# Hybrid decoder step on eight cores: constants of the mixing from two queues, x split between the copies and weights requested ahead of the split in the second projection, state stores on another queue

## What was changed

- project_in, GpSimd: the load of the raw weights of chunk c + 1 is issued ahead of the split of chunk c instead of behind it.
- project_in, copies: of the x tiles taken from scratch, only the first two are split ahead; tile n + 2 is split just ahead of copy n. SyncE issues their loads in the same loop, ahead of its wait for copy n.
- time_mix: four of the seven parameter rows stay on SyncE's queue, now without the wait for the zeroed tile; the table of constants, w2, a2 and the other three go to ScalarE's queue. The rows have a semaphore of their own.
- time_mix: the stores of both states are issued by ScalarE at the end of its steps, and not by SyncE ahead of the last y store.
- window_attention: the masks are loaded between the first keys and the first values, and not first.

```diff
--- before.py
+++ after.py
@@ -181,6 +181,10 @@
                 if c >= RAW and RAW == 1:
                     load(c)
 
+                if few is not None and c and RAW <= c + 1 < len(chunks):
+                    if c - 1 in thin_at:
+                        pool.wait_ge(s["tile_done"], thin_at[c - 1] + 1)
+                    load(c + 1)
                 if c:
                     cw, b = chunk_w[c], c % SLOTS
                     pool.wait_ge(s[f"w_loaded{b}"], 16 * sum(len(w) for w, _ in chunks[b:c + 1:SLOTS]))
@@ -196,10 +200,6 @@
                     g.tensor_tensor(low, raw, high.bitcast(FP32), ALU.subtract).then_inc(s["w_split"], 1)
                 if few is None and RAW > 1 and c + RAW < len(chunks):
                     load(c + RAW)
-                if few is not None and RAW <= c + 1 < len(chunks):
-                    if c - 1 in thin_at:
-                        pool.wait_ge(s["tile_done"], thin_at[c - 1] + 1)
-                    load(c + 1)
                 if c == 0 and pad_rows:
                     for dst, src in pad_rows:
                         pool.dma_start(dst, src).then_inc(s["zeroed"], 16)
@@ -265,11 +265,13 @@
             for t in split_order[0:1]:
                 split(t)
             split_w()
-            for t in split_order[1:]:
+            for t in split_order[1:SLOTS]:
                 split(t)
             for n, (c, (lo, rows, *_)) in enumerate(work):
                 if x_source is not None and c == 0 and n + SLOTS < n_first:
                     split(n + SLOTS)
+                if SLOTS <= n + SLOTS < len(split_order):
+                    split(split_order[n + SLOTS])
                 if n >= ends[0] and (n - ends[0]) % BESIDE == 0 and (n - ends[0]) // BESIDE < len(also):
                     eng.wait_ge(s["tile_done"], n)
                     also[(n - ends[0]) // BESIDE](eng)
@@ -403,14 +405,18 @@
                     load_x(t)
             if mix:
                 load_mu(0)
-            for i, t in enumerate(split_order[SLOTS:], SLOTS):
+            def load_split(i):
+                t = split_order[i]
                 sp.wait_ge(s["x_split"], i - SLOTS + 1)
                 sp.dma_start(x_in[:, i % SLOTS, :, 0:x_rows(t)], x_tiles[t, :, :, 0:x_rows(t)]).then_inc(s[f"x_loaded{i % SLOTS}"], 16)
+
             for n, (c, _) in enumerate(work):
                 if x_source is not None and c == 0 and n + SLOTS + 1 < n_first:
                     load_x(n + SLOTS + 1)
                 if n < n_mix and n == ends[c] - len(chunks[c][1]) and c + 1 < len(REC_SHIFT):
                     load_mu(c + 1)
+                if SLOTS <= n + SLOTS < len(split_order):
+                    load_split(n + SLOTS)
                 done, count = out_sem(n)
                 sp.wait_ge(s[done], count)
                 for half, lo, hi, row, rows, dst in stores_of(n):
@@ -550,7 +556,7 @@
         bank = [psum[:, i, :] for i in range(8)]
         PREP, S_BANK, U_BANK, R_BANK = 2, 3, 5, 6
         s = Sems(nc, ctx, "em",
-                 "cst mu zero half loaded0 loaded1 loaded2 first first_out raw state_in lora_T lora w_mm w_in a_mm2 a_in tanh ld kk sqk ss rs kp "
+                 "cst par mu zero half loaded0 loaded1 loaded2 first first_out raw state_in lora_T lora w_mm w_in a_mm2 a_in tanh ld kk sqk ss rs kp "
                  "cum cprev exps pprev pend_mm pend z_nat b_nat k_nat r_nat rk bonus z_T b_T k_T r_T z_out b_out k_out r_out a_mm "
                  "zb_in masked eye_in x1 y_mm ym tx_mm tx_new zk_mm rhs_mm rhs u_mm u s_mm s_new out_mm y_out "
                  "centred ysq var rstd ynorm gated stored0 stored1 pool dve", kept)
@@ -562,7 +568,7 @@
         c_eye = cst[:, C_EYE:C_ENDS]
         c_ends = cst[:, C_ENDS:]
         LOADS = 3
-        CSTS = 2 * 7 + 1 + 2
+        CSTS, PARS = 1 + 2, 2 * 7
         FIRST_ROWS = SHIFT_W // P
         L = LEVELS - 1
         e_rows = [slice(HD * e, HD * e + HD) for e in range(2)]
@@ -610,6 +616,19 @@
                        rows[:, 3 * GW * e:3 * GW * (e + 1)].rearrange("(c j) n -> j c n", c=NCH))
             yield low[:, t % LORA_RING, :], rows[:, 6 * GW:6 * GW + P]
 
+        params, SP_PARAMS = (w0, a0, k_k, k_a, r_k, gn_g, gn_b), 4
+
+        def row(a):
+            return a.rearrange("(o n) -> o n", o=1)
+
+        def sides(slot, dram):
+
+
+            for e in range(2):
+                for h in range(2):
+                    yield (by_side(S[e_rows[h], slot, :])[:, :, e, :],
+                           dram[e_rows[e], :].rearrange("p (q h v) -> p q h v", q=2, h=2)[:, :, h, :])
+
         def run(parts):
 
             for part, t, *rest in parts:
@@ -618,8 +637,6 @@
 
         @block.sync
         def _(sp):
-            row = lambda a: a.rearrange("(o n) -> o n", o=1)
-
             def load(t):
 
                 if t >= LORA_RING:
@@ -640,22 +657,10 @@
                         sp.dma_start(y_prompt[t * P:(t + 1) * P, GW * e:GW * (e + 1)].rearrange("(c j) n -> j c n", c=NCH),
                                      by_chunk(yout[e_rows[e], b, :])).then_inc(s[f"stored{b}"], 16)
 
-            def sides(slot, dram):
-
-
+            load(0)
+            for i, a in enumerate(params[:SP_PARAMS]):
                 for e in range(2):
-                    for h in range(2):
-                        yield (by_side(S[e_rows[h], slot, :])[:, :, e, :],
-                               dram[e_rows[e], :].rearrange("p (q h v) -> p q h v", q=2, h=2)[:, :, h, :])
-
-            load(0)
-            sp.wait_ge(s["zero"], 1)
-            for i, a in enumerate((w0, a0, k_k, k_a, r_k, gn_g, gn_b)):
-                for e in range(2):
-                    sp.dma_start(par[e_rows[e], i, :], row(a[GW * e:GW * (e + 1)]).broadcast_to([HD, GW])).then_inc(s["cst"], 16)
-            sp.dma_start(cst[:], consts).then_inc(s["cst"], 16)
-            sp.dma_start(w2a2[0:HD, 0, :], w2).then_inc(s["cst"], 16)
-            sp.dma_start(w2a2[HD:P, 1, :], a2).then_inc(s["cst"], 16)
+                    sp.dma_start(par[e_rows[e], i, :], row(a[GW * e:GW * (e + 1)]).broadcast_to([HD, GW])).then_inc(s["par"], 16)
             load(1)
             load(2)
             for j, a in enumerate((row(mu), state_shift)):
@@ -667,15 +672,7 @@
             sp.dma_start(shift_s_out, p_s[DT - 1:DT, 0:SHIFT_W]).then_inc(s["raw"], 16)
             sp.wait_ge(s["first"], 1)
             sp.dma_start(p_sp[0:1, 0:SHIFT_W].rearrange("o (p n) -> (o p) n", n=P), first[0:FIRST_ROWS, 0, :]).then_inc(s["first_out"], 16)
-            def store_state(t, dst, slot):
-                sp.wait_ge(s["s_new"], index[t, 0 if t == NPT else 1] + 2)
-                for here, there in sides(slot, dst):
-                    sp.dma_start(there, here).then_inc(s["state_out"], 16)
-
             for t in range(STEPS):
-                if t - 2 == NPT:
-                    store_state(NPT - 1, state_p_out, 0)
-                    store_state(NPT, state_s_out, 3)
                 if has(t - 2):
                     store(t - 2)
                 if has(t + 4):
@@ -688,7 +685,6 @@
                     next_rows(sp)
             for b in range(SLOTS):
                 sp.wait_ge(s[f"stored{b}"], 32 * len(range(b, NT, SLOTS)))
-            sp.wait_ge(s["state_out"], 16 * 2 * 4)
             sp.wait_ge(s["raw_out"], 32)
 
         @block.gpsimd
@@ -763,6 +759,7 @@
             shift(1)
             norm_k(0)
             pool.wait_ge(s["cst"], 16 * CSTS)
+            pool.wait_ge(s["par"], 16 * PARS)
             keys(0)
             shift(2)
             norm_k(1)
@@ -785,6 +782,7 @@
             v = nc.vector
             do = Seq(dve, s["dve"])
             dve.wait_ge(s["cst"], 16 * CSTS)
+            dve.wait_ge(s["par"], 16 * PARS)
             v.memset(S[:, 0, :], 0.0).then_inc(s["s_new"], 1)
 
             def prep_kk(t):
@@ -1028,11 +1026,23 @@
                         act.wait_ge(s["gated"], t - SLOTS + 1)
                     a.copy(by_side(y[:, t % SLOTS, GW * c:GW * (c + 1)]), of_chunk(GW // 2)).then_inc(s["y_out"], 1)
 
+            def store_state(t, dst, slot):
+                act.wait_ge(s["s_new"], index[t, 0 if t == NPT else 1] + 2)
+                for here, there in sides(slot, dst):
+                    act.dma_start(there, here).then_inc(s["state_out"], 16)
+
             def norm_sq(t):
                 act.wait_ge(s["centred"], t + 1)
                 w = HD * normed(t)
                 a.activation(sqy[:, 0:w], y[:, t % SLOTS, 0:w], ACT.Square).then_inc(s["ysq"], 1)
 
+            act.dma_start(cst[:], consts).then_inc(s["cst"], 16)
+            act.wait_ge(s["zero"], 1)
+            act.dma_start(w2a2[0:HD, 0, :], w2).then_inc(s["cst"], 16)
+            act.dma_start(w2a2[HD:P, 1, :], a2).then_inc(s["cst"], 16)
+            for i, a_ in enumerate(params[SP_PARAMS:], SP_PARAMS):
+                for e in range(2):
+                    act.dma_start(par[e_rows[e], i, :], row(a_[GW * e:GW * (e + 1)]).broadcast_to([HD, GW])).then_inc(s["par"], 16)
             prep_lora(0)
             prep_sq(0)
```

(9 more changed lines are left out.)

## What the kernel has to compute

```python
def even_mix(x, shift_prev, s0, conv_prev, w_in, w_out, rw, conv_w):
    p = x @ w_in
    pA, zA, pB, zB = jnp.split(p, [A_SHIFT_W, A_SHIFT_W + A_WIDTH, A_SHIFT_W + A_WIDTH + 3 * B_WIDTH], axis=-1)
    yA, shift_new, s_new = rwkv7_mix(pA, shift_prev, s0, *rw)      # parameters w0, a0, k_k, k_a, r_k, gn_g, gn_b, w2, a2
    yB, conv_new = short_conv_mix(pB, conv_prev, conv_w)
    y = jnp.concatenate([yA.astype(x.dtype) * jax.nn.silu(zA), yB * jax.nn.silu(zB)], axis=-1) @ w_out
    return y, shift_new, s_new, conv_new

def odd_mix(x, kv_bufs, w_in, w_out):
    p = x @ w_in                                                   # the second projection
    ...
        q, k, v = qkv[:, :, 0, g], qkv[:, :, 1, g], qkv[:, :, 2, g]
        if kv_bufs is None:
            o, lse = dilated_window_attn_prompt(q, k, v, window, dilation)
    ...
# every layer: x <- LayerNorm(alpha * x + mixer(x))
```

## The kernel as it stood

| | us |
|---|---|
| median of 3 runs | 2071.87 (2065.94 to 2079.38) |
| profiled execution, its own time | 2071.35 |
| span of the slowest core (core 7) | 2069.5 |
| mixing, from its first instruction to that of the next stage | 739.3 to 1364.7 |
| second projection, first instruction to attention's first | 1535.5 to 1839.6 |
| busy over the span | PE 86%, DVE 43%, POOL 33%, ACT 19% |

### Profiler output for the unedited kernel

One profiled execution on the slowest core, in us unless ns is written; L12 is line 12 of the kernel. 1 busy time (PEld: TensorE's weight loads), 2 busy tenths in 40 slices (PEclk: granted clock), 3 DMA queues, 4 the chain that ended last, 5 costly groups with the idle time before them and its releaser, 6 DMA issues. The chain is left out here.

```text
span 2069.5 us, 49752 instructions; the slowest of 8 cores (2049.5 to 2069.5 us)
## 1 busy us (share of the span) xinstructions
PE 1781.1 (86%) x21821; PEld 1567.5 (76%) x21821; DVE 894.4 (43%) x1832; ACT 400.4 (19%) x894; POOL 677.3 (33%) x385
## 2 busy tenths in 40 slices
PE   4899999999999938999898999839977999968764
PEld 4899999999999926888787878728855777746521
DVE  4422233443312116677677777645553000014324
ACT  2100000000010003444343344311121000004310
POOL 3022220121132114345353444355521666600102
PEclk9999999999999968999999999969988999979777
DMA  7644435332212063132524330036725433356600
GB/s 185 187 149 145 138 106 146 106 103 85 81 63 62 23 139 72 34 73 48 154 48 125 57 76 13 15 127 196 248 84 179 138 115 126 136 139 192 220 17 22
DMA packets 143762, 226.11 MB, mean 109 GB/s; under 512 B 25352, under 2 KB 93510, under 8 KB 143178
## 3 DMA queue, kind: packets, MB, share of 16 engines
q1 hardware_dynamic: 121734, 146.49, 23.9%
q0 software_dynamic: 17568, 56.01, 10.6%
q10 hardware_dynamic: 4244, 20.42, 3.3%
HBM read 150.40 MB, written 85.02 MB: 114 GB/s over the span
## 5 line engine op out<-in xcount | busy, mean ns | idle before, releaser
L234 PE MATMUL ei_ps<-ei_w_high,x_high 128*128 128x336 f32 (+4 forms) x1616 | 494.7, 306 | 36.5 <-DVEq L302 21.7
L234 PE MATMUL ei_ps<-ei_w_high,x_low 128*128 128x336 f32 (+4 forms) x1616 | 494.7, 306 | 0.0
L234 PE MATMUL ei_ps<-ei_w_low,x_high 128*128 128x336 f32 (+4 forms) x1616 | 494.2, 306 | 0.0
L234 PEld LDWEIGHTS ei_ps<-ei_w_high,x_high 128*128 128x128 f32 (+2 forms) x1616 | 297.2, 184 | 40.2 <-DVEq L302 21.7
L234 PEld LDWEIGHTS ei_ps<-ei_w_low,x_high 128*128 128x128 f32 (+2 forms) x1616 | 297.6, 184 | 1.8
L234 PEld LDWEIGHTS ei_ps<-ei_w_high,x_low 128*128 128x128 f32 (+2 forms) x1616 | 296.6, 184 | 1.8
L193 POOL TENSOR_TENSOR ei_w_high<-ei_w,ei_one 128x2688 fp32r<-128x2688 f32 (+1 forms) x13 | 54.3, 4174 | 508.9 <-PE ei_ps L234 495.8
L234 PE MATMUL oi_ps<-oi_w_high,x_high 128*128 128x512 f32 (+1 forms) x352 | 142.9, 406 | 26.4 <-DVE oi_stage L287 12.6
L234 PE MATMUL oi_ps<-oi_w_high,x_low 128*128 128x512 f32 (+1 forms) x352 | 141.8, 403 | 0.0
L234 PE MATMUL oi_ps<-oi_w_low,x_high 128*128 128x512 f32 (+1 forms) x352 | 141.3, 401 | 0.0
L317 DVE TENSOR_TENSOR ei_stage<-ei_ps,ei_mu 128x336 f32<-128x336 f32 (+5 forms) x85 | 42.7, 502 | 173.1 <-PE ei_ps L234 138.0
(11 more groups left out here) (274 smaller groups left out, 3229.5 us busy)
## 6 DMA issues: line engine op xcount, KB each, us to landing
w_raw<-in_odd_w_in POOLq DMA_DIRECT2D x10, 2048.0 KB, 9.8
em_rkv<-s_p SPq DMA_DIRECT2D x32, 384.0 KB, 5.4
em_rkv<-s_p_before POOLq DMA_DIRECT2D x32, 384.0 KB, 6.3
s_p<-oi_stage SPq DMA_DIRECT2D x42, 256.0 KB, 2.1
s_p<-ei_stage SPq DMA_DIRECT2D x60, 168.0 KB
s_p_before<-ei_stage SPq DMA_DIRECT2D x60, 168.0 KB
ei_x_in<-in_xT SPq DMA_DIRECT2D x15, 512.0 KB, 5.4
out_kv_sample<-in_cache ACTq DMA_DIRECT2D x15, 512.0 KB, 4.4
```

The lines of the kernel that those rows point to most:

```text
L234: mm = nc.tensor.matmul(ps[n % NB][0:rows, 0:cw], x[:, k, lo:lo + rows], y[:, b, k, 0:cw], start=(k == 0 and i == 0), stop=(k == KD - 1 an ...
```

## Forecast, written ahead of the run

Second projection PE-bound with holes, mixing's start waiting for constants, its end for SyncE's issues. Terms -10.5, +10.5, -3, -2 and -1 summed to -6 us, called no change: 2066 us, range 2052 to 2077.

## Timing with the edit

New time over old: 1.0153, so slower.

| | change | before, beside it | ratio, 95% interval |
|---|---|---|---|
| measurement of record | 2106.37 us | 2068.9 us | 1.0153 [1.0104, 1.0201] |
| the same kernel measured later (last experiments) | 2096.39 us | 2076.92 us | 1.0083 [1.0057, 1.0109] |

The times are medians of all runs; the ratios leave out the runs in which a die was in the chip's slower state (without them the change took 2101.1 and 2091.8 us). The change made the kernel slower, by 0.8% to 1.5%; 2066 us was forecast, with a range of 2052 to 2077. The intervals of the two measurements just touch, and the profiles show what differs: in the first one the cores of both dies worked at a granted clock of 0.81 for much of the second projection, in the later one they did not. Which chip the first measurement was taken on is not on record; the later one was on chip 9.

A forecast was written before the change was run, and what follows sets the result against it.

The forecast's parts named there:

- 6 us of gains elsewhere: Outside the second projection: mixing's constants -3 us, state stores -2, masks behind the first keys in attention -1.
- Splitting x between the copies: Second projection, chunk 0: PE's 12.6 us wait and 3 us of slow clock go, starving costs about 5; net -10.5 us.
- The weights requested ahead of the split: Second projection: splits of chunks 2, 4, 6, 8 start 2.9 us later, +11.5; last hole, 1.1 us, closes; net +10.5 us.
- its strongest way to slower: Second projection: four holes grow to 4 to 6 us, clock falls after each, chunk 0's starving doubles: 2086 us.
- The constants from two queues: Mixing's start: DMA engines 0.83 busy, so a second queue can compress only 3.7 us of 22; -3 us taken.
- The state stores: Mixing's end: the last y store stands behind a group of 2.49 us of issues; -2 us taken.
- The masks behind the first keys: Window attention: masks loaded behind the first keys; -1 us taken.

The follow-up runs named there:

- both projection parts: Kernel before with x tiles split between the copies and weights requested ahead of the split, nothing of mixing or masks: ratio 1.0044 [1.0023, 1.0066].

## Looking back

### Why the prediction was wrong

The forecast was 2066 us, no change, from a gain in the second projection's first chunk that a later split of the weights would cancel, and 6 us of gains elsewhere. The measured outcome is slower: 2106.37 us against 2068.9 in the measurement of record, 2096.39 against 2076.92 when the change was measured again.

**Main cause.** In the second projection GpSimd starts the splits of chunks 2, 4, 6 and 8 later by 2.9 us each, as it must first see the thin matmuls that read the same raw slot, and then issue the load; PE already waited for these splits. In the kernel before, only that delay was put in, with no load moved ahead: from the end of chunk 0 the stage took 248.0 us instead of 234.3, 13.7 us more, and the kernel 1.0072 of its time. With the whole change, measured again, it was 248.6 us, and with the load put back behind the split 234.8. In the measurement of record it was 264.9 us. The further 16.3 us, the largest single term there, went with a granted clock of 0.81, held for 149 to 229 us of the stage, at which PE's full-sized matmuls started 0.263 us apart instead of 0.232; by these numbers 150 us at 0.81 cost about 18 us, an estimate. The forecast had no such term. What brought the 0.81 is open: the profiles with the parts of the change showed none, nor did the whole change measured again, where it was 0.83% slower, not 1.53%, and the kernel before did not show it in its profile. The kernel alone did not decide it in the measurement of record either: in three of its four runs of the change all eight cores had a mean granted clock of 0.913 to 0.931, but in the fourth cores 4 to 7 had 0.936 to 0.940 and spans of 2072 to 2087 us, close to the 0.937 to 0.941 and 2070 to 2083 us of the profile taken later.

**Splitting x between the copies: right in kind, too large.** Forecast: -10.5 us, as PE's one wait of 12.6 us for the copies in chunk 0 of the second projection would go and x tiles would come every 7.5 us. The wait was gone, x loads came 7.6 us apart, and PE waited about 4 us for x tiles in chunk 0 (5 forecast) in the measurement of record. With both projection parts chunk 0 became 5.8 to 9.7 us shorter. But with the weights requested behind the split again it became only 1.2 us shorter: their 2 MB landed among the x loads and PE waited up to 7.5 us for a tile. The weights requested ahead gave 3.7 us of chunk 0 by themselves, which the forecast put at nothing. Most of the gain there needs both parts.

**The weights requested ahead of the split: the holes right, their price not.** Forecast: +10.5 us, the sum of what PE's waits for GpSimd's split (the holes) would grow by. They grew from 9.6 to 21.0 us, 11.4 more, as the durations had said (1.95 us of thin matmuls, 0.92 us of issue, four times). The step that failed is that a hole costs its own length: the stage behind chunk 0 grew by 14.3 us. The 2.9 us beyond the holes went with a lower clock: with the delay alone the granted clock stood at 0.5 for 23.7 us behind chunk 0 instead of 9.5, and PE's matmuls start 0.427 us apart there. The forecast knew this only as its strongest way to slower, 2086 us, with 0.06 for anything slower by over 1%.

**The constants from two queues: wrong sign.** Forecast: -3 us, as a second queue would fill the idle part of the DMA engines. Measured with this part alone: the first matmul of the mixing at 24.1 us of the stage instead of 19.3, and 1.0029 of the kernel's time. The step that failed was to read the first wait as one for the constants only, because it was put down to the last of them, and to leave out what the second queue's transfers do to the others. In the kernel before, the last constant landed at 19.3 us and tile 0's shifted rows at 16.3, so 3.0 us were to be had. With two queues tile 0's own rows landed 2.7 us later, beside the constants, so GpSimd issued the shifted rows at 8.9 us instead of 6.1; the last of them then took 13.8 us instead of 8.9 to land, beside the rows of tiles 1 and 2, requested 6 us sooner. With the whole change the first matmul came at 24.5 and 24.7 us. The DMA share of the first 22 us was 0.83 before and 0.89 with the change. The Trainium skill, page "Trainium Kernel Development and Optimization", section "Key Constraints", says that all issuing queues run on the same 16 DMA engines and interleave, and that several issuers only save issue time; the trace agrees, as the constants landed sooner and tile 0's rows later.

**The state stores: forecast -2 us, measured 0.** SyncE issued the last y store 0.7 us after GpSimd's last write began instead of 2.9, but the next stage began 9.6 to 9.7 us after that write on every core of every kernel. The kernel before (core 7) and the change (core 5, measured later):

```profile
1355.11 0.72 POOL L760 TENSOR_TENSOR em_yout<-em_y,em_yout 128x256 f32<-128x256 f32 x1
...
1357.97 1.07 SPq L638 DMA_DIRECT2D s_yas<-em_yout  x2
1364.72 0.10 POOL L1491 MEMSET eo_half<- 128x1 f32 x1 [8.89 <-POOLq L92]
```

```profile
1361.66 0.72 POOL L756 TENSOR_TENSOR em_yout<-em_y,em_yout 128x256 f32<-128x256 f32 x1
1362.41 0.76 SPq L655 DMA_DIRECT2D s_yas<-em_yout  x2
1371.28 0.10 POOL L1506 MEMSET eo_half<- 128x1 f32 x1 [8.90 <-POOLq L92]
```

From write to next stage 9.61 and 9.62 us. The store was not what ended last; what was, no run here isolates. Nor was this part run alone. From the first matmul to the next stage the mixing took 600.0 us before and 598.9 to 601.3 us with the whole change, so the stores on ScalarE show neither a gain nor a cost.

**The masks behind the first keys: right about the wait, no gain seen in time.** Forecast -1 us; attention's first PE instruction came 6.7 us after the stage's start instead of 9.0. What follows the second projection, window attention included, took 226.5 and 226.2 us with the change against 222.7 before, and 226.1 with the projection parts alone and the masks first; it varies too much from core to core (219 to 230 us) for 2 us to show.

The sum for the later measurement: 7.0 us in the second projection and about 5 in the mixing, 12 of the 12 to 23 us that its interval (0.57% to 1.09%) allows. What may be left was not traced to a part.

### What to carry to other kernels

Before a load is moved ahead of the work that hides it, look at what its slot has to wait for: that wait moves too, and here it put 2.9 us in front of a split on which PE already waited. Price a hole in front of TensorE with more than its length (here 14 us for 11). Where the DMA engines are nearly full (0.83 busy here), an earlier request delays others: name the transfer that the first instruction will then wait for.

### What the hardware showed

- In one profile the granted clock was 0.81 for 149 to 229 us of the second projection, with short falls to 0.5 in between; all four cores of a die entered it together, but two of them left it some 75 us before the other two. In the profile of the same kernel taken later it never was.
- At 0.81 the 128x512 matmuls start 0.263 us apart instead of 0.232, so they take 1.13 times as long and not 1.23 times. At 0.50 it is 0.427 us.
- VectorE's subtraction of an x tile takes 1.23 us alone. The second of these two took 8.45 us, of which GpSimd was at its split of the weights for 8.04; the two together 9.59 us (change, core 6):

```profile
1548.30 9.59 DVE L296 TENSOR_TENSOR x_low<-gates_in,x_high 128x1024 fp32r<-128x1024 f32 x2
...
1579.24 1.23 DVE L296 TENSOR_TENSOR x_low<-gates_in,x_high 128x1024 fp32r<-128x1024 f32 x1 [5.60 <-ACT x_high L354]
```
